# First tile's norm roots moved to ScalarE, its copies split between two engines, weight chunks and map product reordered

### What is the reference?

```python
for l in range(2):
    hn = rmsnorm(x, pre_norm[l])                       # x (2, 8192, 1024) float32
    proj = hn @ w_in[l]                                # 1024 -> 3072, in parts b, c, h, z_a, u, z_b of 512
    y_a = b * causal_conv3(c * h, conv_w[l], conv_b[l]) * silu(z_a)
    p = trailing_mean(u, windows 2, 4, 8, 16) - u      # one window for each 128 channels
    y_b = (p @ w_pool[l]) * pool_scale[l] * silu(z_b)  # a 128 x 128 map for each window
    x = x + rmsnorm(concat(y_a, y_b) @ w_out[l], post_norm[l])
```

### Which lines change?

The roots of the first tile are computed on ScalarE as a logarithm and an exponential, and the transposed parts 1, 0 and 3 of that tile are copied out by VectorE, part 2 by ScalarE as before. GpSimd issues C, the u columns, H and ZB in a row once x's fourth part is there (before: C and H once the third is there). The map product stands behind the first group. BU and BZ change places in the first block, the counts of WM change, SyncE issues x ahead of everything, ScalarE issues the gain row, and ScalarE's function table for Silu is loaded by a stage of its own (WS).

```diff
+def root_before(l, i):
+    return (l, i) == (0, 0)
...
     def first_block():
         group(("AC", 0, 0, 0))
-        put(("TR", 0, 0, 1))
+        put(("TR", 0, 0, 1), ("WP", 0, 0, 0), ("WP", 0, 0, 1))
         group(("AH", 0, 0, 0))
-        put(("TR", 0, 1, 1), ("WP", 0, 0, 0), ("WP", 0, 0, 1), ("AT", 0, 0, 0))
+        put(("TR", 0, 1, 1), ("AT", 0, 0, 0))
+        group(("BU", 0, 0, 0))
         group(("BZ", 0, 0, 0))
         put(("TR", 0, 2, 1))
-        group(("BU", 0, 0, 0))
         put(*[("UH",) + b for b in following.pop(0)])
         group(("AC", 0, 0, 1))
...
-    put(("GB", 0, 0, 0), ("WM", 0, 24, 0))
+    put(("GB", 0, 0, 0), ("WM", 0, 20, 0))
     early(1, 0)
     early(0, 0)
-    put(("LQ", 0, Q_C, 0), ("LQ", 0, Q_H, 0))
+    put(("LQ", 0, Q_C, 0), ("LU", 0, 0, 0), ("LQ", 0, Q_H, 0), ("LQ", 0, Q_ZB, 0))
+    put(("TR", 0, 1, 0), ("WM", 0, 8, 0))
     early(2, 0)
+    put(("TR", 0, 0, 0), ("WM", 0, 14, 0))
     early(3, 0)
-    put(("TR", 0, 1, 0), ("WM", 0, 10, 0), ("TR", 0, 0, 0), ("WM", 0, 16, 0), ("LU", 0, 0, 0), ("LP", 0, 0, 0))
-    early(0, 1)
-    put(("TR", 0, 2, 0), ("WM", 0, 12, 0), ("TR", 0, 3, 0), ("WM", 0, 24, 0), ("LQ", 0, Q_ZB, 0))
+    put(("PQ", 0, 0, 1), ("TR", 0, 2, 0), ("WM", 0, 16, 0), ("TR", 0, 3, 0), ("WM", 0, 24, 0))
+    put(("PR", 0, 0, 1), ("XT", 0, 0, 1), ("LP", 0, 0, 0), ("LQ", 0, Q_Z, 0))
     early(1, 1)
-    put(("LQ", 0, Q_Z, 0), ("LQ", 0, Q_B, 0))
+    put(("LQ", 0, Q_B, 0))
     early(2, 1)
+    put(("WS", 0, 0, 0))
...
+    turned_by_dve = [("TR", 0, 1, 0), ("TR", 0, 0, 0), ("TR", 0, len(PARTS[0]) - 1, 0)]
...
 # SyncE
-                        if i == 0:
-                            e.dma_start(out=grow_of, in_=gains[0, 0, 0:1, :]).then_inc(d_grow, 16)
...
-                        if i == 0:
+                        if i == 1:
                             e.dma_start(out=par_sb[:], in_=par[:, :]).then_inc(d_par, 16)
...
 # ScalarE
+                e.dma_start(out=grow_of, in_=gains[0, 0, 0:1, :]).then_inc(d_grow, 16)
                 e.wait_ge(ones_set, 1)
-                e.activation(out=warm_sb[:], in_=ones_sb[:, 0:1], func=AF.Square)
+                e.activation(out=warm_sb[:], in_=ones_sb[:, 0:1], func=AF.Ln)
...
+                    elif kind == "PR" and root_before(l, i):
+                        n = nPQ[("PQ", l, b, i)]
+                        st = pre_sb[0:PARTS[i][b][1], n - 1, :]
+                        e.wait_ge(pre_summed, n)
+                        if n == 1:
+                            e.wait_ge(eps_set, 1)
+                        e.activation(out=st[:, 1:2], in_=st[:, 0:1], func=AF.Ln,
+                                     bias=eps_sb[0:PARTS[i][b][1], :]).then_inc(pre_ln, 1)
+                        e.wait_ge(pre_ln, n)
+                        e.activation(out=st[:, 2:3], in_=st[:, 1:2], func=AF.Exp, scale=-0.5).then_inc(pre_rstd_act, 1)
+                    elif kind == "WS":
+                        e.activation(out=warm_sb[:], in_=ones_sb[:, 0:1], func=AF.Silu)
-                    elif kind == "TR":
+                    elif kind == "TR" and s not in turned_by_dve:
...
 # VectorE
+                    elif s in turned_by_dve:
+                        at, rows, _ = PARTS[i][b]
+                        e.wait_ge(group_done, nG[s])
+                        e.tensor_copy(out=xs_of(l, i)[:, :, at:at + rows],
+                                      in_=turn_bank(s)[:, :, 0:rows]).then_inc(xs_copied_dve, 1)
...
 # GpSimd
+                e.memset(eps_sb[:], EPS).then_inc(eps_set, 1)
...
                         if b == Q_C:
-                            e.wait_ge(d_x[0][2], 16)
+                            e.wait_ge(d_x[0][3], 16)
                         e.dma_start(out=win_sb[0][:, b, :, :], in_=w_in[0, 0, :, b, :, :]).then_inc(d_w0[b], 16)
...
-                    elif kind == "PR":
+                    elif kind == "PR" and not root_before(l, i):
```

More of the change, by code:

```diff
@@ L305, in build_nc @@
     nXT = count("XT")
-    nTR = count("TR")
+    turned_by_dve = [("TR", 0, 1, 0), ("TR", 0, 0, 0), ("TR", 0, len(PARTS[0]) - 1, 0)]
+    nTR = {s: n + 1 for n, s in enumerate(s for s in plan if s[0] == "TR" and s not in turned_by_dve)}
+    nPR = {s: n + 1 for n, s in enumerate(s for s in plan if s[0] == "PR" and not root_before(s[1], s[3]))}
     nWP = count("WP")
@@ L363, in build_nc @@
         power_sb = sb("power", [128, 1], F32)
+        eps_sb = sb("eps", [128, 1], F32)
         corr_sb = sb("corr", [128, 16], F32)
@@ L410, in build_nc @@
         xs_copied = sem("xs_copied")
+        xs_copied_dve = sem("xs_copied_dve")
+        eps_set = sem("eps_set")
+        pre_ln = sem("pre_ln")
+        pre_rstd_act = sem("pre_rstd_act")
         om_summed = sem("om_summed")
@@ L532, in wut_landed, with copied_by @@
             return (d_wut, 16 * (j + 1)) if l > 0 else (d_wut0[j], 16)
+        def copied_by(s):
+            return (xs_copied_dve, turned_by_dve.index(s) + 1) if s in turned_by_dve else (xs_copied, nTR[s])
         def wait_drained(e, s):
@@ L549, in wait_drained @@
             elif kind == "TR":
-                e.wait_ge(xs_copied, nTR[s])
+                e.wait_ge(*copied_by(s))
             else:
@@ L621, in wait_part @@
                     if by_pe(l, i):
-                        e.wait_ge(xs_copied, nTR[("TR", l, p, i)])
+                        e.wait_ge(*copied_by(("TR", l, p, i)))
                     else:
@@ L859, in _ @@
                         q = nPQ[("PQ", l, b, i)]
-                        e.wait_ge(pre_rstd, q)
+                        if root_before(l, i):
+                            e.wait_ge(pre_rstd_act, q)
+                        else:
+                            e.wait_ge(pre_rstd, nPR[("PR", l, b, i)])
                         if l == 0:
@@ L1035, in _ @@
                                         op1=ALU.add).then_inc(pre_mean, 1)
-                        e.wait_ge(pre_mean, n)
+                        e.wait_ge(pre_mean, nPR[s])
                         e.tensor_tensor(out=st[:, 2:3], in0=st[:, 1:2], in1=power_sb[0:rows, :],
```

### What does the profiler show before the change?

The page is one execution under the profiler, slowest core; times in us unless marked ns, Lnnn a source line. Parts: engine busy times, 40 slices in busy tenths (PEclk is TensorE's granted clock), DMA queues, the critical chain, the costliest instruction groups (busy, mean ns, idle before and its releaser), DMA issues.

```text
span 477.3 us, 9731 instructions; the slowest of 8 cores (476.2 to 477.3 us)
## 1 busy us (share of the span) xinstructions
PE 466.9 (98%) x2690; PEld 256.6 (54%) x2690; DVE 332.3 (70%) x495; ACT 202.2 (42%) x438; POOL 193.5 (41%) x358
## 2 busy tenths in 40 slices
PE   7999999999999999999999999999999999999995
PEld 4855555555554444555555565555555444455552
DVE  3465677869776776777677778768677567666766
ACT  5653444444434442654344434334443433333335
POOL 3734333564624452453244335425543343232120
PEclk9999999999999999999999999999999999999999
DMA  7899996391100004133979377212321022101114
GB/s 214 160 155 215 213 171 105 101 266 33 24 2 22 23 2 88 30 67 60 155 128 145 68 130 131 69 49 67 89 69 45 22 66 68 46 0 46 44 45 177
DMA packets 37927, 43.09 MB, mean 90 GB/s; under 512 B 29137, under 2 KB 29265, under 8 KB 37362
## 3 DMA queue, kind: packets, MB, share of 16 engines
q0 software_dynamic: 4752, 17.04, 22.7%
q1 hardware_dynamic: 33122, 25.43, 19.2%
HBM read 44.23 MB, written 8.39 MB: 110 GB/s over the span
## 4 chain that ended last, share of the span: by engine, by line
PE 94%; DMA 1%; issue 1%; ACT 1%; POOL 1%; DVE 1%; DVEq 0%; SPq 0%; ACTq 0%; POOLq 0%
PE bank L643 69%; PE bank L737 23%; DMA xh_sb<-x_in 1%; PE bank L659 1%; PE bank L697 1%; PE bank L670 1%; DVE xt L867 0%; ACT sz L803 0%; POOL pre L1034 0%; ACT squares L758 0%; POOL pre L1037 0%; PE bank L716 0%; POOL win L1008 0%; PE bank L638 0%; ACT xs L763 0%
## 5 line engine op out<-in xcount | busy, mean ns | idle before, releaser
L643 PE MATMUL bank<-xs,win 128*128 128x384 bf16 (+5 forms) x1920 | 345.1, 337 | 1.0 <-ACT xs L763 0.7
L643 PEld LDWEIGHTS bank<-xs,win 128*128 128x128 bf16 x1920 | 186.6, 98 | 149.7 <-issue 2.1
L737 PE MATMUL bank<-wout,y 128*128 128x512 bf16 x504 | 117.6, 379 | 0.0
L1092 POOL TENSOR_TENSOR y<-c,sz 128x384 bf16<-128x384 f32 (+2 forms) x40 | 43.8, 1094 | 153.2 <-DVE c L898 135.5
L737 PEld LDWEIGHTS bank<-wout,y 128*128 128x128 bf16 x504 | 49.3, 98 | 55.0
L966 DVE TENSOR_TENSOR og<-bank,gpost 128x512 f32<-128x512 f32 x63 | 43.1, 688 | 50.1 <-ACT squares L820 49.3
L781 ACT ACTIVATE c<-ch,par_sb 128x384 f32<-128x384 f32 (+2 forms) x40 | 29.2, 730 | 110.7 <-DVE ch L880 110.6
L820 ACT ACTIVATE squares<-bank 128x512 bf16<-128x512 f32 x63 | 37.5, 595 | 81.8 <-PE bank L737 81.5
L891 DVE SCALAR_TENSOR_TENSOR c<-ch,par_sb,c 128x384 f32<-128x384 f32 (+2 forms) x80 | 51.5, 644 | 21.0 <-ACT c L781 16.8
L867 DVE SCALAR_TENSOR_TENSOR xt<-x_sb,pre,gpre 128x1024 bf16<-128x1024 f32 x32 | 41.0, 1282 | 10.4 <-POOL pre L1037 6.8
L803 ACT ACTIVATE sz<-bank 128x384 f32<-128x384 f32 (+2 forms) x80 | 39.5, 503 | 14.2 <-PE bank L643 14.1
(11 more groups left out here) (66 smaller groups left out, 235.2 us busy)
## 6 DMA issues: line engine op xcount, KB each, us to landing
x_sb<-x_in SPq DMA_DIRECT2D x16, 512.0 KB, 9.1
o<-x_sb SPq DMA_DIRECT2D x15, 512.0 KB, 2.6
win<-w_in POOLq DMA_DIRECT2D x7, 768.0 KB, 13.7
wout<-w_out POOLq DMA_DIRECT2D x4, 1024.0 KB, 23.3
win<-w_in POOLq DMA_DIRECT2D x7, 512.0 KB, 9.3
win<-w_in POOLq DMA_DIRECT2D x5, 256.0 KB, 6.5
og<-w_u POOLq DMA_DIRECT2D x4, 256.0 KB, 9.1
gpost<-gains SPq DMA_DIRECT2D x2, 512.0 KB, 12.6
```

Source lines behind the costliest of these rows:

```text
L643: mm = e.matmul(b[:, f:w], lhsT=win_sb[j][:, q, k, :], rhs=xs_of(l, i)[:, k, f:w], start=(k == 0), stop=(k == KC - 1))
L737: mm = e.matmul(bank[0:rows, :], lhsT=y_of(l, i)[:, k, at:at + rows], rhs=wout_sb[:, h, k, :], start=(k == order[0]), stop=(k == order[-1]))
L1092: e.tensor_tensor(out=y_of(l, i)[:, b, fo:w], in0=c_sb[n % 2][:, fo:w], in1=sz_sb[z % 3][:, fo:w], op=ALU.mult).then_inc(ya_done, 1)
```

### How long did it take before?

| what | value |
|---|---|
| median time of the kernel before | 479.26 us |
| the profiled execution: its time, its span | 478.87 us, 477.3 us |
| TensorE busy | 466.9 us (98%) |
| first group of the first tile, first group of the second | 19.40 us, 27.72 us |
| roots on GpSimd: addition, power | 0.19 us (halo part 1.03), 0.54 to 0.57 us |
| copy of a transposed part of 128 tokens on ScalarE | about 1.0 us |
| TensorE busy, 0 to 10, 10 to 20, 20 to 28, 28 to 40 us | 6.43, 9.70, 7.34, 12.00 us |

### What was predicted before the run?

TensorE was taken to bound the kernel; -0.7 + 0.5 + 0.5 us made +0.3 us, or -0.2 us with the pool weights in time. It expected 479.2 us, range 478.0 to 480.2, with 0.98 for within 2%.

### What happened to the run time?

Slower: a run takes 1.3% more time than it did.

The changed kernel takes 485.36 us (median; 484.30 to 486.30) against 479.14 us, a ratio of 1.0128 with a 95% interval of 1.0105 to 1.0151: about 6 us slower. Its profiled execution took 484.89 us, with a span of 483.4 us on core 3.

A forecast was written before the change was run, and what follows sets the result against it.

The forecast's parts named there:

- What bounds the kernel: Whole kernel: TensorE bounds it, busy 466.9 of 477.3 us; the change is worth what it moves the second tile's first matmul.
- The start of the first group, 0.7 us gained: First tile: third transpose 1.0 us sooner, four more warming matmuls cost 0.4 us, first group opens near 18.7 us.
- The roots on ScalarE: First tile: logarithm and exponential take 0.295 + 0.203 us, some 0.6 us with hand-over, against about 1.0 us on GpSimd.
- The first weight chunk doesn't hold the start: First group: its weight chunk is asked for at about 10.0 instead of 10.6 us and doesn't delay the group.
- The wait at the second tile, 1.2 us instead of 0.66: Second tile: last transpose directly ahead of the group reading it, copy between takes 1.0 us; 0.5 us lost.
- The map product is wanted at 20.7 us and its pool weights land near 21.2 us, 0.5 us lost: First tile: product moves from 22.98 us; pool weights, issued at about 15.8 us behind one more chunk, hold it 0.5 us.
- The strongest way to the other side: Four chunks in a row crowd pool weights and second tile's x; map product waits until 23 us: 481 us, within 2%.

### Why was the prediction wrong?

The forecast was 479.2 us, no change to speak of; the kernel took 485.36 us, 1.28% more (interval 1.05 to 1.51%).

The main cause: the map product was moved to where TensorE wants it at 19.3 us, and its 32 KB of pool weights, issued behind four chunks of 256 KB, landed at 23.7 us (core 3). TensorE waited 4.6 us on core 3, and 3.2 us or more on every core, since its order of work lets nothing pass the product. On seven of eight cores the granted clock then fell from 2.4 to 1.2 GHz, and core 3 took 9.76 us from the product to the second tile instead of the 7.13 us of the core that kept its clock. With the first block's order of groups put back alone the kernel took 481.2 us, with the pool weights alone issued second in the row of loads 482.0 us, and with the block's order put back and the loads issued C, H, u columns, pool weights, ZB 480.4 us, against 478.6 to 479.0 before.

Point by point:

- *What bounds the kernel.* Right. It was argued that TensorE does, and that the change is worth what it moves the second tile's first group by. That group moved by 7.17 us on core 3 and by 4.82 on core 7; the spans grew by 7.2 and 5.0 us.
- *The start of the first group, 0.7 us gained.* Near by the median over the cores, which went from 18.26 to 17.34 us, 0.9 us. On core 6, whose trace the forecast was read from, it went from 19.40 to 17.32 us, 1.4 us further than the 18.7 forecast; part of that is that two transposes which had taken 1.01 and 1.06 us there took 0.61, as they did on core 3 of the kernel before, so it isn't the change's. The roots on ScalarE did as forecast: 0.29 + 0.20 us. VectorE copied a transposed part in 0.67 us, where 1.1 was assumed.
- *The first weight chunk doesn't hold the start.* Wrong. C was asked for at 10.3 to 11.3 us and not at 10.0, and all eight cores waited for it, 0.2 to 1.5 us. The later release isn't shown to be the reason: on core 3 C landed at 17.2 us in both kernels, asked for at 10.03 us before and at 11.30 us after. In the changed kernel a sooner start would have gained nothing, since TensorE waits for the pool weights behind it.
- *The wait at the second tile, 1.2 us instead of 0.66.* Right in kind, small in size: it measured 1.48 us on every core, so 0.8 us were lost on core 6, where 0.5 was forecast.
- *The map product is wanted at 20.7 us and its pool weights land near 21.2 us, 0.5 us lost.* This is the step that failed. It took the landing time of the old row, 5.3 us from the issue, and let the chunk ahead add next to nothing. But that time was measured with less work queued ahead. In the new order it was 8.6 us on core 3 and 7.0 to 8.6 us over the cores. With the ZB chunk moved behind the pool weights the wait was 3.05 us instead of 4.58 on core 3, and 2.8 instead of 3.8 us by the median over the cores, so one chunk ahead is worth about 1 to 1.5 us. The time at which the product is wanted was off too: with the sooner start it was wanted at 19.3 us. On core 6 the wait of 3.66 us is the 0.5 us of the forecast, 1.4 us of sooner demand and 1.8 us by which the product came later than 21.2 us. The term should have been near 4 us.
- *What the sum left out.* The clock. A wait was priced at its own length, and here waits of 3.2 to 4.6 us cost another 1.5 to 2.6 us on seven of eight cores. With the wait filled by 66 matmuls that nobody reads, the stretch behind it took 7.22 us on core 3, no core's clock fell, and the kernel took 483.3 us. The Trainium skill, "TensorE: Matmul & The Clock Gate", section "HAM oscillation — how this bites in real kernels", describes waits for data that let the clock fall, so that the matmuls behind them start at half rate; the clock rows of core 3, 1.00 to 0.50 and back near 29.5 us, agree.
- *The strongest way to the other side.* The prediction named the right mechanism here, the row of chunks crowding the pool weights, but gave it 481 us for a product at 23 us. On core 6 the product did come at 22.96 us, but the span of that core grew by 5.0 us and not by 1.8, and the clock has 2.5 us of that. On the slowest core the product came at 23.91 us.

The new order of the first block and the rest of the change cost more together than apart. By the ratios they cost 0.49% and 0.48% alone and 1.28% together; the difference, 0.31% or 1.5 us, is no larger than the three intervals leave open. The spans of the cores show it more clearly. Their median over all executions is 476.6 to 476.7 us in the kernel before, 478.1 us with the new block order alone, 477.5 us with the rest alone and 482.3 us with both, so 1.5 and 0.8 us apart and 5.6 us together. That fits one long wait with a fall of the clock in the place of short ones; it isn't the clock alone, since with the wait filled and the clock up the median span still was 480.3 us.

Still open is 0.29% (0.15 to 0.43%) that is left with the block's order and the order of the loads put back. There the median span of a core is 476.6 us as before, and the rest is on single cores: four of eight waited 0.9 to 1.8 us for the ZB chunk, which was issued sooner and landed later than before, and on two of them the clock fell. Whether the release by x's fourth part or the longer row makes it land late wasn't tried.

### What carries over to other kernels?

Before a consumer is moved forward, write down when its data lands in the new order of the queue, one time for each transfer ahead of it. The time from issue to landing in an old trace holds only for the queue it was measured in. Issue in the order in which the engine wants the data. With the pool weights second in the row the wait for them was gone, but TensorE waited 0.8 to 2.4 us for the h chunk instead, so every load of the row has to be in time for its own group. Where the DMA engines are busy anyway expect little from issuing sooner: here a chunk asked for 2.7 to 4.9 us sooner landed no sooner on any core. A wait of some microseconds on TensorE is to be priced with the half clock that may follow it, here 1.5 to 2.6 us more.

### What did the runs show of the hardware that was not expected?

- The length of a wait alone didn't say whether the clock fell. Core 7 of the changed kernel stood still for 3.82 us and kept 1.00, and core 5 fell after 3.23 us. With the block's order put back core 6 fell to 0.50 after 2.45 us (its windows below). With the order of the loads put back too, core 3 fell after 1.71 us (and 0.36 us a little ahead of it), while core 1 kept 1.00 after 1.80 us.

```profile
20.00:22.00 2.00, 0.01 (x1) 0.04 (x2) 1.28 (x1) 0.66 (x1) 2.00 (x5) 1.00 1.02 123
22.00:24.00 2.00, 2.00 (x12) 1.20 (x13) 0.01 (x1) 0.00 (x0) 0.66 (x3) 0.75 1.03 126
24.00:26.00 2.00, 2.00 (x17) 1.68 (x16) 0.56 (x1) 1.17 (x2) 0.19 (x1) 0.50 1.01 167
```

- A chunk issued 2.7 us sooner landed 2.1 us later (the ZB chunk on core 3: 16.48 to 22.6 us in the kernel before, 13.77 to 24.7 us in the changed one with the block's order and the order of the loads put back). It landed 0.1 to 2.1 us later on all eight cores.
- VectorE copies a transposed part of 128 x 1024 bf16 from PSUM in 0.67 us, where ScalarE takes 1.00 us.
